# One core: the first expert's rows by one-hot products instead of lists and a gather

## The chip, the cores and the metric

One core of a Trainium2 chip. The metric is the device time of one execution in microseconds, as the median of several runs; lower is better. Engines: PE (TensorE, matrix products), DVE (VectorE), ACT (ScalarE), POOL (GpSimd) and SP (SyncE, which here only issues the loads of weights). Each works through its own instructions in their order, and they wait for each other by semaphores written out by hand.

## What is computed

One layer for 512 tokens of width 1024: a mix of retention and sparse attention, then a mixture of 32 experts, of which every token takes 4. All of it in float32. The part around the change, cut to what matters (`h` holds the 512 normalised rows; a block is up to 128 rows of one expert):

```python
logits = h @ router_w + router_b
top_vals, top_idx = lax.top_k(logits, 4)
gates = softmax(top_vals)
# the (token, k) pairs sorted by expert, each expert's list padded to blocks of 128 rows
xs = h[rows_tok].reshape(n_blocks, 128, D)
def expert_block(xb, e):
    gu = xb @ w_gu[e] + b_gu[e]            # 1024 x 2048
    gate, up = split(gu)                   # clipped at 7
    glu = gate * sigmoid(1.702 * gate)
    return ((up + 1.0) * glu) @ w_down[e] + b_down[e]
y = segment_sum(ys * rows_g, rows_tok)
```

and at the end `rms_norm(x + g2 * y)`.

## The kernel before

The tokens stand in T = 4 blocks of 128 (t = 0 to 3). After the mixing part, each block passes through these steps, which PE, DVE and ACT take turns in:

- `mixed(t, q)` on PE: output product of the mixing part, half q of the columns; `residual(t, q)` on DVE adds it to the rows `xs`.
- `normal(t)` on ACT, with `inverse(t)` on DVE: the RMS norm. The result is `xn2[:, t, :]` (tokens on partitions), the normalised rows without the shift and scale of the norm.
- `turn_rows(t)` on PE transposes them; `h2(t)` on ACT applies the scale and shift and writes `hT` (features on partitions).
- `router_logits(t)` on PE; `choose(t)` on DVE finds the 4 experts of every token and writes `hot` (one-hot over the experts for each of the 4) and their sum `hot32`.
- `counts(t)` on PE: for every token and expert, how many tokens came before it with the same expert, by a product of a triangle of ones (`after`) and of ones with `hot32`. This is the token's row in the expert's block.
- `place(t)` on DVE and `places(t)` on PE: the tables that map (block of expert, row) to (token, k), by one-hot products summed over all t.

When all four blocks are done, DVE copies the table out of PSUM (`tabT`), makes the lists of tokens and targets for the 32 experts (`lists(0, E)`), and POOL gathers the rows of expert 0 from a copy of `xn2` in DRAM into `xg` by an indirect DMA (`take_rows`, L640). PE transposes `xg` (`x_turn`, L1373), ACT applies scale and shift into `xgT` and makes `x_hi` (`x_parts`), and DVE makes `x_lo` (`x_rest`). Meanwhile a second part of the table is made, for experts with more than 128 rows (`table_in`, `table_full`, `tables_ready`, L1357 to L1366).

The loop over the experts (items i) follows. Each weight is split into a high part `e_hi` in fp32r, which ACT makes (`hi`), and a rest `e_lo`, which DVE makes (`lo`), and every product is three fp32r matmuls: hi by hi, hi by lo, lo by hi. A chunk is 128 x 2048 of weights: 8 chunks of gate/up (`gate_up`: 96 matmuls into banks 0 to 3, after 4 matmuls for the bias, L1393), then 4 chunks of down. Four chunks of `e_hi` and `e_lo` are kept (PARTS = 4), and the raw weights come into a ring of 6 slots that SP loads; a slot is free when `lo` has been made of it. The first item has only gate/up (`opening(0)`); from then on, item i's gate/up goes with item i-1's down. The rows of the next item are gathered during an item and turned after its gate/up product.

The order on each engine is written out by hand. On PE, before:

```python
places(0); counts(1); router_logits(2); turn_rows(3)
places(1); router_logits(3); counts(2); counts(3); places(2); places(3)
# table: transpose, sum, choice
x_turn(0, 0); x_turn(0, 1); opening(0)
```

Small products alternate over the banks 4, 5 and 6 of PSUM (`dbank`), `places` sums in bank 7, and the turned rows go to banks 6 and 7. `dve_taken` counts what DVE has taken out of these banks, and `dfree` waits for it.

Of the kernel before, what the change touches and what calls it, by code (L numbers as in the profile page):

```python
# [8 lines left out]
ALU = mybir.AluOpType  # L9
# [8 lines left out]
P = 128  # L18
# [78 lines left out]
def build(nc, x, c, ada_w, ada_b, norm1_g, w_in, mix_scale, w_o, norm2_g, router_w, router_b,  # L97
# [12 lines left out]
    with ctx:  # L110
# [3 lines left out]
        def sem(name):  # L114
            return ctx.enter_context(nc.semaphore(name))
# [55 lines left out]
        isq = view(4608, 2 * K, P)  # L171
        isl = view(5632, 2 * K, P)
# [134 lines left out]
        lists_ready = sem("lists_ready")  # L307
        gate_diff, gate_exp = sem("gate_diff"), sem("gate_exp")
# [34 lines left out]
        def raw(s):  # L343

            return ring[:, s * SLOT:(s + 1) * SLOT]
# [22 lines left out]
        def dbank(j):  # L368

            return bank[3] if j == D_RG + T - 1 else bank[4 + j % 3]  # L370
# [177 lines left out]
        def _(pool):  # L548
# [73 lines left out]
            done(nc.gpsimd.memset(xg, 0.0))  # L622
            pool.dma_start(g2_row, g_dram[1].partition_broadcast(P)).then_inc(last_rows_in, 16)
# [10 lines left out]
            pool.wait_ge(lists_ready, 1)  # L634
# [21 lines left out]
            take_rows(slice(0, 1))  # L656
            choose_bias(sel_g, slice(0, 1), sel_g_ready)
            choose_bias(sel_d, slice(0, 1), sel_d_ready)
            pool.wait_ge(xt_full, 2)
            pool.wait_ge(gathered, 16)  # L660
            take_rows(slice(1, 2))

            def bring(i, nxt, after):

                pool.wait_ge(g_bias_used, i + 1)
                choose_bias(sel_g, nxt, sel_g_ready)
                pool.wait_ge(xt_full, i * 2 + 4)
                pool.wait_ge(gathered, i * 16 + 32)
                take_rows(after)
# [58 lines left out]
        def _(a):  # L728
# [205 lines left out]
            normal(0)  # L934
            normal(1)
            h2(0)
            h2(1)
            normal(2)
            h2(2)
            normal(3)  # L940
            h2(3)

            def hi(period, c):

                a.wait_ge(*period.landed(c))
                if period.i is not first or c >= PARTS:
                    a.wait_ge(chunk_used, period.at(c) - (PARTS - 1))
                copy(e_hi[:, c % PARTS, :], raw(period.raw_slot(c))).then_inc(hi_ready, 1)

# [23 lines left out]
            first = 0  # L974

# [22 lines left out]
            a.wait_ge(*half_done(W_HALVES - 1))  # L998
            for c in range(PARTS):
                hi(Opening(0), c)  # L1000
# [29 lines left out]
        def _(pe):  # L1030
# [280 lines left out]
            def counts(t):  # L1311

                pe.wait_ge(hot_ready, t + 1)
                j = D_[f"c{t}"]
                dfree(j)
                for u in range(t + 1):
                    mm = pe.matmul(dbank(j)[:, 0:E], after if u == t else ones[:], hot32[:, u, :],
                                   start=(u == 0), stop=(u == t))
                mm.then_inc(dve_full, 1)

            def places(t):

                pe.wait_ge(places_ready, t + 1)
                for k in range(K):
                    n = (t % 2) * K + k
                    mm = pe.matmul(bank[7][:, 0:P], isl[:, n, :], isq[:, n, :], start=(t == 0 and k == 0),
                                   stop=(t == T - 1 and k == K - 1))
                mm.then_inc(places_used, 1)
# [27 lines left out]
            pe.wait_ge(table_in, 1)  # L1356
            pe.transpose(bank[1][:, 0:P], tabT, ident[:]).then_inc(table_full, 1)  # L1357

            pe.wait_ge(table_in, 2)
            pe.matmul(bank[2][:, 0:1], after, flag[:], start=True, stop=True).then_inc(table_full, 1)  # L1360

            pe.wait_ge(table_in, 3)
            pe.matmul(bank[4][:, 0:16], tab, sel16[:], start=True, stop=True)
            pe.matmul(bank[5][0:96, 0:16], q_mod, sel16[:], start=True, stop=True)
            pe.matmul(bank[4][0:1, 32:48], eid[:], sel16[:], start=True, stop=True)
            pe.matmul(bank[4][0:1, 48:49], ones[:, 0:1], flag[:], start=True, stop=True).then_inc(table_full, 1)  # L1366
# [18 lines left out]
            def gate_up(period):  # L1385
# [9 lines left out]
                for c in range(GU):  # L1395
# [7 lines left out]
                    mm.then_inc(chunk_used, 1)  # L1403

# [22 lines left out]
            def opening(i):  # L1427
                gate_up(Opening(i))
                pe.wait_ge(gathered, i * 16 + 32)
                for half in range(2):  # L1430
                    if i == 0:
                        pe.wait_ge(xt_taken, half + 1)
                    else:
                        pe.wait_ge(alo_ready, i * 2 + (half - 1))
                    x_turn(i + 1, half)

            def steady(i):
# [5 lines left out]
                pe.wait_ge(gathered, i * 16 + 32)  # L1443
# [11 lines left out]
            pe.wait_ge(gathered, 16)  # L1455
            pe.wait_ge(table_in, 1)
# [17 lines left out]
        def _(v):  # L1474
# [221 lines left out]

            def bias_parts():
# [22 lines left out]
            residual(3, 0)  # L1720
            place(0)
            choose(1)
            residual(3, 1)
            inverse(3)
            place(1)
            choose(2)
            choose(3)
            place(2)
            place(3)
            v.wait_ge(places_used, T)  # L1730
            nc.vector.tensor_copy(tabT, bank[7][:, 0:P]).then_inc(table_in, 1)
# [11 lines left out]
            done(nc.vector.tensor_copy(hot96[:, 0:E], hot_first[0:96, :]))  # L1743
            lists(0, E).then_inc(lists_ready, 1)
            v.wait_ge(table_full, 1)
            done(nc.vector.tensor_copy(tab, bank[1][:, 0:P]))

# [3 lines left out]
            lo(Opening(0), 0)  # L1751
            v.wait_ge(table_full, 2)
            done(nc.vector.tensor_copy(pos[:], bank[2][:, 0:1]))
            ts(sel16[:], iota_p[:, 0:16], pos[:, 0:1], flag[:, 0:1], ALU.is_equal, ALU.mult).then_inc(table_in, 1)
            tt(dgate[:], top8[:, :, 0:K], top8[:, :, 0:1].broadcast_to((P, T, K)), ALU.subtract).then_inc(gate_diff, 1)
            lo(Opening(0), 1)
# [5 lines left out]
            v.wait_ge(xn2_stored, 16 * T)  # L1762
            lo(Opening(0), 2)
            lo(Opening(0), 3)
            x_rest(0)
            v.wait_ge(gate_exp, 1)
            done(nc.vector.tensor_reduce(ss[:, 0:T], gates[:], AX.X, ALU.add))
            done(nc.vector.reciprocal(ri[:, 0:T], ss[:, 0:T]))
            tt(gates[:], gates[:], ri[:, 0:T].unsqueeze(2).broadcast_to((P, T, K)), ALU.mult).then_inc(gates_ready, 1)
# [23 lines left out]
            def opening(i):  # L1793
                period, after = Opening(i), Later(i + 1)
                for c in range(PARTS, GU):
                    lo(period, c)
# [72 lines left out]
```

## Time and profile before

| | us |
|---|---|
| median of 3 runs (lowest to highest) | 1586.02 (1584.14 to 1586.43) |
| the profiled execution | 1584.33 |
| its span, first to last instruction | 1582.2 |
| PE busy | 1486.6 (94%) |
| DVE busy | 1266.6 (80%) |
| ACT busy | 1071.5 (68%) |
| POOL busy | 373.3 (24%) |
| DMA: mean over the span | 306 GB/s |

The profile lists the instructions of one execution by engine and line of the kernel, says what ended the idle time before them, and follows the chain of waits back from the last instruction. "PEld" is the load of a stationary operand, which runs beside PE.
### The profile page before, as it was taken

How to read it: one execution, taken by the hardware profiler on the slowest of the kernel's cores; microseconds unless marked ns; L12 is line 12 of the kernel's file. 1: busy time of each engine (PE TensorE's matmuls, PEld its weight loads, DVE VectorE, ACT ScalarE, POOL GpSimd, SP SyncE). 2: the span in 40 equal slices, each digit the busy share in tenths (PEclk: the TensorE clock that was granted, in tenths of full speed). 3: DMA queues.
4: the chain of work that ended last, by engine and by line, in shares of the span. 5: the costliest groups of instructions: out<-in, count | busy, mean ns of one | idle time of the engine just before them, and what ended most of it. 6: DMA issues, size and time to landing. Idle time of an engine off the chain costs nothing.

```text
span 1582.2 us, 20827 instructions
## 1 busy us (share of the span) xinstructions
PE 1486.6 (94%) x7004; PEld 1168.6 (74%) x7004; DVE 1266.6 (80%) x1122; ACT 1071.5 (68%) x1136; POOL 373.3 (24%) x335
## 2 busy tenths in 40 slices
PE   3999988995899999999999999999999999999983
PEld 1667864454688888888888888888888888888872
DVE  1476756266798998999999999899999999998992
ACT  4342347243677788877777778888777777888871
POOL 1000010201122332222322223322233323333221
PEclk9999999995999999999999999999999999999996
DMA  9555520343699999999999999999999999999974
GB/s 332 171 173 210 209 84 1 93 193 123 261 344 377 369 377 379 355 380 368 374 362 363 376 374 374 373 371 363 375 369 375 353 370 374 377 377 374 359 267 134
DMA packets 96143, 483.96 MB, mean 306 GB/s; under 512 B 23528, under 2 KB 32848, under 8 KB 43792
## 3 DMA queue, kind: packets, MB, share of 16 engines
q1 hardware_dynamic: 83200, 450.47, 73.3%
q0 software_dynamic: 12912, 33.10, 8.8%
q8 instruction: 18, 0.29, 0.1%
q14 instruction: 13, 0.11, 0.0%
HBM read 469.34 MB, written 23.61 MB: 312 GB/s over the span
## 4 chain that ended last, share of the span: by engine, by line
PE 89%; DVE 4%; ACT 3%; DMA 2%; issue 1%; SPq 1%; POOLq 0%; DVEq 0%; POOL 0%; ACTq 0%
PE bank L1401 15%; PE bank L1400 15%; PE bank L1402 15%; PE bank L1422 7%; PE bank L1424 7%; PE bank L1423 7%; PE bank L1094 3%; PE bank L1095 3%; PE bank L1096 3%; PE bank L1283 3%; PE bank L1381 2%; PE bank L1393 2%; PE bank L1373 2%; PE bank L1051 1%; PE bank L1410 1%
## 5 line engine op out<-in xcount | busy, mean ns | idle before, releaser
L1534 DVE TENSOR_TENSOR e_lo<-ring,e_hi 128x2048 fp32r<-128x2048 f32 x384 | 868.5, 2289 | 94.4 <-ACT e_hi L738 93.9
L738 ACT ACTIVATE e_hi<-ring 128x2048 fp32r<-128x2048 f32 x384 | 728.5, 1914 | 236.4 <-PE bank L1402 235.2
L1400 PE MATMUL bank<-e_hi,x_hi 128*128 128x512 f32 x1024 | 406.1, 397 | 2.0 <-DVE e_lo L1534 2.0
L1401 PE MATMUL bank<-e_lo,x_hi 128*128 128x512 f32 x1024 | 402.8, 393 | 0.0
L1402 PE MATMUL bank<-e_hi,x_lo 128*128 128x512 f32 x1024 | 399.3, 390 | 0.0
L1400 PEld LDWEIGHTS bank<-e_hi,x_hi 128*128 128x128 f32 x1024 | 193.0, 188 | 48.7 <-DVE e_lo L1534 2.8
L1402 PEld LDWEIGHTS bank<-e_hi,x_lo 128*128 128x128 f32 x1024 | 193.0, 188 | 40.3
L1401 PEld LDWEIGHTS bank<-e_lo,x_hi 128*128 128x128 f32 x1024 | 193.1, 189 | 40.0
L1422 PE MATMUL bank<-e_hi,act_hi 128*128 128x512 f32 x512 | 208.5, 407 | 0.1
L1424 PE MATMUL bank<-e_hi,act_lo 128*128 128x512 f32 x512 | 202.1, 395 | 0.0
L1423 PE MATMUL bank<-e_lo,act_hi 128*128 128x512 f32 x512 | 201.3, 393 | 0.0
L684 POOL COPY future<-future 128x1 int32 (+1 forms) x32 | 63.4, 1983 | 369.2 <-DVE area L1790 369.2
L651 POOL COPY gidx<-routes 128x1 int32 (+1 forms) x34 | 15.3, 449 | 437.0 <-PE bank L1373 437.0
L1422 PEld LDWEIGHTS bank<-e_hi,act_hi 128*128 128x128 f32 x512 | 97.0, 189 | 24.9 <-DVE act_lo L1547 1.0
L1424 PEld LDWEIGHTS bank<-e_hi,act_lo 128*128 128x128 f32 x512 | 96.6, 189 | 22.6
L1423 PEld LDWEIGHTS bank<-e_lo,act_hi 128*128 128x128 f32 x512 | 96.9, 189 | 21.5
L741 ACT ACTIVATE area<-bank,modB,a 128x128 f32<-128x128 f32 x264 | 98.5, 456 | 19.1 <-PE bank L1373 19.1
L1493 DVE TENSOR_TENSOR w_lo<-ring,w_hi 128x1024 fp32r<-128x1024 f32 (+1 forms) x24 | 28.3, 1182 | 46.1 <-ACT w_hi L738 45.9
L645 POOL COPY sel_d<-hot 96x128 bf16 (+1 forms) x33 | 63.8, 1933 | 0.0
L686 POOL DMA_INDIRECT sum_rows<-area,future x32 | 57.5, 1798 | 10.0 <-POOL future L684 10.0
L1283 PE MATMUL bank<-ring,hT 128*128 128x512 f32 x128 | 55.9, 594 | 2.8 <-issue 1.4
L1541 DVE TENSOR_TENSOR x_lo<-area,x_hi 128x512 fp32r<-128x512 f32 x66 | 45.4, 688 | 13.5 <-ACT x_hi L738 13.5
(244 smaller groups left out, 1670.7 us busy)
## 6 DMA issues: line engine op xcount, KB each, us to landing
ring<-in_w_gu SPq DMA_DIRECT2D x256, 1024.0 KB, 8.7
ring<-in_w_down SPq DMA_DIRECT2D x128, 1024.0 KB, 7.3
ring<-in_ada_w SPq DMA_DIRECT2D x24, 1024.0 KB, 9.3
ring<-in_w_in SPq DMA_DIRECT2D x9, 1024.0 KB, 7.1
ring<-in_w_o SPq DMA_DIRECT2D x4, 1024.0 KB, 6.0
ring<-in_w_in SPq DMA_DIRECT2D x10, 256.0 KB, 6.0
sum_rows<-xs POOLq DMA_DIRECT2D x5, 512.0 KB, 4.6
xs<-in_x SPq DMA_DIRECT2D x4, 512.0 KB, 4.9
```

The lines of the kernel that those rows point to most:

```text
L645: pool.tensor_copy(sel[:], hot96[:, at].broadcast_to((96, P))).then_inc(ready, 1)
L684: pool.tensor_copy(aidx.bitcast(I32), add_i[:, before]).then_inc(aidx_ready, 1)
L738: return nc.scalar.activation(dst, src, ACT.Copy, scale=scale)
L741: return nc.scalar.activation(dst, src, ACT.Identity, scale=scale, bias=bias)
L1283: mm = pe.matmul(dbank(j)[:], hT[:, k, t * P:(t + 1) * P], w[:, k % 2, q * 512:(q + 1) * 512], start=(k == 0), stop=(k == KD - 1))
L1400: pe.matmul(bank[b][:], x_hi[:, c, :], hi, start=False, stop=False)
L1401: pe.matmul(bank[b][:], x_hi[:, c, :], lo, start=False, stop=False)
L1402: mm = pe.matmul(bank[b][:], x_lo[:, c, :], hi, start=False, stop=(c == GU - 1))
L1422: pe.matmul(bank[4 + q][:], act_hi[:, kk, :], hi, start=False, stop=False)
L1423: pe.matmul(bank[4 + q][:], act_hi[:, kk, :], lo, start=False, stop=False)
L1424: mm = pe.matmul(bank[4 + q][:], act_lo[:, kk, :], hi, start=False, stop=(kk == KD - 1))
L1534: tt(e_lo[c % PARTS][:], raw(period.raw_slot(c)), e_hi[:, c % PARTS, :].bitcast(F32), ALU.subtract).then_inc(lo_ready, 1)
```

## The change

The rows of expert 0 are selected by products from the rows in SBUF. `first_places(t)` on DVE writes a one-hot matrix (token by row of the block), and `first_rows(t)` on PE multiplies `xn2[:, t, :]` by it, summed over the four blocks in banks 6 and 7; the result comes out with the features on partitions, so there is neither a gather nor a transpose for this item. The banks are first set to zero by products of zeros. `places` moves to bank 4, and the small products after `mixed(3, 1)` use banks 3 and 5. `places(3)` and the rest of the table are put between the chunks of the first gate/up product (`beside_first`). ACT makes hi of chunks 0 and 1 before `normal(2)`; DVE makes lo of the first eight chunks at set places in its order. POOL no longer gathers for item 0; it waits for the lists only before item 1's gather.

```diff
 def dbank(j):
+    if j > D_["o31"]:
+        return bank[5 if (j - D_["o31"]) % 2 else 3]
...
@@ gpsimd @@
+nc.gpsimd.memset(zeros, 0.0).then_inc(zeros_ready, 1)
...
-pool.wait_ge(lists_ready, 1)
...
-take_rows(slice(0, 1))
+pool.wait_ge(hot_table_ready, 1)
 choose_bias(sel_g, slice(0, 1), sel_g_ready)
 choose_bias(sel_d, slice(0, 1), sel_d_ready)
-pool.wait_ge(xt_full, 2)
-pool.wait_ge(gathered, 16)
+pool.wait_ge(lists_ready, 1)
 take_rows(slice(1, 2))
...
@@ scalar @@
 normal(0)
 normal(1)
 h2(0)
 h2(1)
+a.wait_ge(*half_done(W_HALVES - 1))
+hi(Opening(0), 0)
+hi(Opening(0), 1)
 normal(2)
...
-for c in range(PARTS):
+for c in range(2, PARTS):
     hi(Opening(0), c)
 x_parts(0)
 a.wait_ge(gate_diff, 1)
 nc.scalar.activation(gates[:], dgate[:], ACT.Exp).then_inc(gate_exp, 1)
+opening(0)
 a.wait_ge(tables_ready, 1)
-opening(0)
...
@@ tensor @@
 def dfree(j):
-    if j >= 3 and j != D_RG + T - 1:
+    if j > D_["o31"]:
+        pe.wait_ge(dve_taken, j - 1)
+    elif j >= 3 and j != D_RG + T - 1:
         pe.wait_ge(dve_taken, j - 2)
 def counts(t):
-    pe.wait_ge(hot_ready, t + 1)
...
     for u in range(t + 1):
+        pe.wait_ge(hot_ready, u + 1)
 def places(t):
     pe.wait_ge(places_ready, t + 1)
+    if t == 0:
+        pe.wait_ge(dve_taken, D_["o31"] + 1)
...
+def first_rows(t):
+    pe.wait_ge(first_ready, t + 1)
+    pe.wait_ge(xn2_ready, t + 1)
+    if t == 0:
+        pe.wait_ge(zeros_ready, 1)
+        for half in range(2):
+            pe.matmul(bank[6 + half][:], ident[:], zeros[:], start=True, stop=False)
+    for half in range(2):
+        for q in range(4):
+            k = 4 * half + q
+            mm = pe.matmul(bank[6 + half][:, q * P:(q + 1) * P], xn2[:, t, k * P:(k + 1) * P],
+                           first_slots[:, t, :], start=False, stop=(t == T - 1 and q == 3))
+        if t == T - 1:
+            mm.then_inc(xt_full, 1)
...
 turn_rows(3)
 places(1)
+first_rows(0)
+first_rows(1)
 router_logits(3)
 counts(2)
 counts(3)
+first_rows(2)
+first_rows(3)
 places(2)
-places(3)
...
+def beside_first(c):
+    if c == 1:
+        places(3)
+    if c == 3:
+        table_turned()
+    if c == 4:
+        table_summed()
+    if c == 6:
+        table_chosen()
...
-x_turn(0, 0)
-x_turn(0, 1)
 pe.wait_ge(bias_ready, 1)
+opening(0)
 pe.wait_ge(tables_ready, 1)
-opening(0)
...
@@ vector @@
+def first_places(t):
+    done(nc.vector.tensor_copy(first_rank[:, t:t + 1], dbank(D_[f"c{t}"])[:, 0:1]))
+    ts(first_slots[:, t, :], iota_p, first_rank[:, t:t + 1], hot32[:, t, 0:1], ALU.is_equal,
+       ALU.mult).then_inc(first_ready, 1)
...
 v.wait_ge(late_consts, 1)
+nc.vector.tensor_copy(hot96[:, 0:E], hot_first[0:96, :]).then_inc(hot_table_ready, 1)
 residual(2, 0)
 residual(2, 1)
 choose(0)
 inverse(2)
+lo(Opening(0), 0)
 residual(3, 0)
+first_places(0)
 place(0)
 choose(1)
 residual(3, 1)
 inverse(3)
+first_places(1)
 place(1)
 choose(2)
+lo(Opening(0), 1)
 choose(3)
+first_places(2)
+first_places(3)
 place(2)
+tt(dgate[:], ...)
+x_rest(0)
+v.wait_ge(xn2_stored, 16 * T)
+lo(Opening(0), 2)
 place(3)
+lo(Opening(0), 3)
 v.wait_ge(places_used, T)
...
+lo(Opening(0), 4)
+lo(Opening(0), 5)
...
+lo(Opening(0), 6)
...
+lo(Opening(0), 7)
...
```

A wait for the counts of its block stands ahead of each `first_places`. `beside_first(c)` is called after chunk c of the first gate/up product. On DVE, `lists(0, E)` stands between `lo` of chunks 3 and 4, the table's turned and summed parts after `lo` of chunks 5 and 6, and the gates and the last lists after `lo` of chunk 7. Before, `lo` of chunks 0 to 3, `x_rest(0)` and the gates stood between and after the table steps, and `lo` of chunks 4 to 7 in `opening(0)`.

## Rows read from the trace of the kernel before

**Rows 1.** The page: granted clock in 40 slices (part 2), the commonest matmul (part 5).
```profile
PEclk9999999995999999999999999999999999999996
...
L1400 PE MATMUL bank<-e_hi,x_hi 128*128 128x512 f32 x1024 | 406.1, 397 | 2.0 <-DVE e_lo L1534 2.0
```

**Rows 2.** Stretches: length, busy time by engine (instructions), granted clock, DMA share, GB/s.
```profile
350.00:352.00 2.00, 1.02 (x8) 0.79 (x7) 1.93 (x9) 1.82 (x6) 1.36 (x3) 0.74 1.01 424
...
352.00:358.00 6.00, 6.00 (x30) 6.00 (x29) 1.91 (x10) 6.00 (x7) 0.00 (x0) 0.50 0.64 261
...
388.00:390.00 2.00, 2.00 (x9) 1.59 (x9) 0.00 (x0) 0.00 (x0) 0.00 (x0) 0.87 0.05 18
```

**Rows 3.** Chain of waits, 344 to 390 us: start, duration, what.
```profile
353.63 3.27 PE bank L1307 x16
...
370.29 7.84 DMA area<-xn_rows,gidx
...
384.42 1.86 PE bank L1393 x4
...
386.28 0.43 PE bank L1400
...
389.44 0.23 PE bank L1400
```

**Rows 4.** Timeline of PE, 296 to 420 us: start, duration, instructions, idle before.
```profile
328.13 7.13 PE L1283 MATMUL bank<-ring,hT 128*128 128x512 f32 x16 [1.36 <-DVE area L1646]
...
335.10 1.04 PE L1297 MATMUL bank<-ident,area 128*128 128x128 f32 x8
...
337.90 7.11 PE L1283 MATMUL bank<-ring,hT 128*128 128x512 f32 x16
...
344.85 1.05 PE L1326 MATMUL bank<-area 128*128 128x128 f32 x8
...
349.48 1.09 PE L1297 MATMUL bank<-ident,area 128*128 128x128 f32 x8 [1.42 <-ACT area L738]
...
351.55 2.08 PE L1326 MATMUL bank<-area 128*128 128x128 f32 x8 [0.98 <-DVE area L1694]
...
358.63 1.49 PE L1317 MATMUL bank<-routes,ones 128*128 128x32 f32 x6 [0.47 <-DVE routes L1667]
...
372.73 0.61 PE L1363 MATMUL bank<-sel,routes 128*128 128x16 f32 x2 [2.14 <-DVE sel L1754]
...
409.13 1.04 PE L1373 MATMUL bank<-ident,area 128*128 128x128 f32 x8
```

**Rows 5.** Timeline of ACT, 290 to 450 us.
```profile
326.37 2.90 ACT L741 ACTIVATE hT<-bank,modB,a 128x128 f32<-128x128 f32 x8 [9.56 <-PE bank L1297]
...
330.29 1.06 ACT L919 ACTIVATE area<-xs 128x1024 f32<-128x1024 f32 x1 [1.02 <-DVE xs L1648]
...
332.05 1.15 ACT L738 ACTIVATE area<-xs,ri 128x1024 f32<-128x1024 f32 x1 [0.29 <-DVE ri L1653]
...
352.93 7.34 ACT L738 ACTIVATE e_hi<-ring 128x2048 fp32r<-128x2048 f32 x4
...
379.33 1.50 ACT L741 ACTIVATE area<-bank,modB,a 128x128 f32<-128x128 f32 x4 [19.06 <-PE bank L1373]
```

**Rows 6.** Timeline of DVE, 330 to 450 us.
```profile
336.76 0.29 DVE L1675 TENSOR_TENSOR routes<-routes,bank 128x128 f32<-128x128 f32 x1
...
339.00 1.11 DVE L1694 TENSOR_SCALAR area<-dist,rank,tok 128x128 f32<-128x128 f32 x4
...
369.88 2.29 DVE L1534 TENSOR_TENSOR e_lo<-ring,e_hi 128x2048 fp32r<-128x2048 f32 x1
...
372.08 0.15 DVE L1753 COPY pos<-bank 128x1 f32<-128x1 f32 x1
```

**Rows 7.** Timeline of POOL, 330 to 450 us.
```profile
373.16 2.08 POOL L645 COPY sel_g<-hot 96x128 bf16<-96x128 bf16 x1
...
375.20 0.28 POOL L645 COPY sel_d<-hot 96x128 bf16<-96x128 bf16 x1
```

More of the change, by code:

```diff
@@ L170, in build @@
         lgt = view(4352, T, E)
-        isq = view(4608, 2 * K, P)
-        isl = view(5632, 2 * K, P)
+        isq = view(11264, 2 * K, P)
+        isl = view(12288, 2 * K, P)
+        first_slots = view(7680, T, P)
+        first_rank = view(8192, T)
+        zeros = view(8256, S)
         xg = view(16384, D)
@@ L933, in h2 @@
                     last.then_inc(act_taken, 1)
[L934 to L941, printed above, removed]
+            first = 0
             def hi(period, c):
@@ L949, in hi @@
                 copy(e_hi[:, c % PARTS, :], raw(period.raw_slot(c))).then_inc(hi_ready, 1)
+            normal(0)
+            normal(1)
+            h2(0)
+            h2(1)
+            a.wait_ge(*half_done(W_HALVES - 1))
+            hi(Opening(0), 0)
+            hi(Opening(0), 1)
+            normal(2)
+            h2(2)
+            normal(3)
+            h2(3)
             def x_parts(i):
@@ L1323, in places @@
                 pe.wait_ge(places_ready, t + 1)
+                if t == 0:
+                    pe.wait_ge(dve_taken, D_["o31"] + 1)
                 for k in range(K):
                     n = (t % 2) * K + k
-                    mm = pe.matmul(bank[7][:, 0:P], isl[:, n, :], isq[:, n, :], start=(t == 0 and k == 0),
+                    mm = pe.matmul(bank[4][:, 0:P], isl[:, n, :], isq[:, n, :], start=(t == 0 and k == 0),
                                    stop=(t == T - 1 and k == K - 1))
@@ L1351, in _, with table_turned, table_summed, table_chosen @@
             counts(3)
+            first_rows(2)
+            first_rows(3)
             places(2)
-            places(3)
[L1356 to L1366, printed above, removed]
+            def table_turned():
+                pe.wait_ge(table_in, 1)
+                pe.transpose(bank[5][:, 0:P], tabT, ident[:]).then_inc(table_full, 1)
+            def table_summed():
+                pe.wait_ge(table_in, 2)
+                pe.matmul(bank[5][:, P:P + 1], after, flag[:], start=True, stop=True).then_inc(table_full, 1)
+            def table_chosen():
+                pe.wait_ge(table_in, 3)
+                pe.matmul(bank[4][:, 0:16], tab, sel16[:], start=True, stop=True)
+                pe.matmul(bank[5][0:96, 0:16], q_mod, sel16[:], start=True, stop=True)
+                pe.matmul(bank[4][0:1, 32:48], eid[:], sel16[:], start=True, stop=True)
+                pe.matmul(bank[4][0:1, 48:49], ones[:, 0:1], flag[:], start=True, stop=True).then_inc(table_full, 1)
+            def beside_first(c):
[7 more added lines that the diff above has]
+                    table_chosen()
             def x_turn(i, half):
@@ L1750, in _ @@
             nc.vector.memset(flag[0:E, :], 0.0).then_inc(table_in, 1)
-            lo(Opening(0), 0)
+            lo(Opening(0), 6)
             v.wait_ge(table_full, 2)
-            done(nc.vector.tensor_copy(pos[:], bank[2][:, 0:1]))
+            done(nc.vector.tensor_copy(pos[:], bank[5][:, P:P + 1]))
             ts(sel16[:], iota_p[:, 0:16], pos[:, 0:1], flag[:, 0:1], ALU.is_equal, ALU.mult).then_inc(table_in, 1)
-            tt(dgate[:], top8[:, :, 0:K], top8[:, :, 0:1].broadcast_to((P, T, K)), ALU.subtract).then_inc(gate_diff, 1)
-            lo(Opening(0), 1)
+            lo(Opening(0), 7)
+            v.wait_ge(gate_exp, 1)
+            done(nc.vector.tensor_reduce(ss[:, 0:T], gates[:], AX.X, ALU.add))
+            done(nc.vector.reciprocal(ri[:, 0:T], ss[:, 0:T]))
+            tt(gates[:], gates[:], ri[:, 0:T].unsqueeze(2).broadcast_to((P, T, K)), ALU.mult).then_inc(gates_ready, 1)
             v.wait_ge(table_full, 3)
@@ L1761, in _ @@
             lists(E, 48).then_inc(tables_ready, 1)
[L1762 to L1769, printed above, removed]
             v.wait_ge(last_rows_in, 32)
@@ L1794, in opening @@
                 period, after = Opening(i), Later(i + 1)
-                for c in range(PARTS, GU):
+                for c in range(PARTS if i else GU, GU):
                     lo(period, c)
```

24 lines of the change are left out of this document (14 added, 10 removed).

## The prediction

> **What bounds the kernel now.** I read the page first. The loop over the experts is a chain of TensorE (PE) products: the commonest of its matmuls, 1024 of them, waited 2.0 us in all, and the granted clock is at full in every slice but slice 10 (395 to 435 us) and the ends [rows 1]. So the loop is a rigid block of PE work that ends earlier by as much as it starts earlier, and what counts is the stretch ahead of it. The stretches by engine come next [rows 2]: from 351 us the granted clock is 0.5 (the lower level, 1.2 GHz), and it comes back between 388 and 390, a little after the first gate/up product has begun. Then the chain of waits [rows 3]: router products of the last token block until 356.9; VectorE (DVE) work and PE's place sums; 7.84 us of gather; and the first gate/up product with its bias rows at 384.42. By PE's own timeline [rows 4] that product ends at 409.13, where the next rows are turned. What the change can move is this pair, 384.42 and 409.13.
>
> **The change part by part.** The old chain from the router product to the gate/up product was 384.42 - 356.90 = 27.5 us [rows 3]. I follow the new one.
>
> 1. *Before the last block.* The copy of the expert table (0.2 us) now sits on DVE ahead of residual(2,0), whose product released PE at 328.13 [rows 4]: +0.2. ScalarE (ACT) now makes hi(0) and hi(1) between h2(1), which ended at 329.27, and normal(2), which began at 330.29 [rows 5]. Four of them took 7.34, so one is 1.84 [rows 5]: normal(2) begins at 329.27 + 3.7 = 333.0, and its rows are ready 2.91 us later (330.29 to 333.20), at 335.9. PE reached the turning of these rows at 335.10, now at 335.3 [rows 4], and waits 0.6: mixed(3,1), which began at 337.90, is late by 0.7 to 0.8. lo(0), 2.29 [rows 6], follows on DVE behind the reciprocal of block 2, from 334.6 to 336.9; residual(3,0), queued behind it, frees a bank that PE needs at 338.7, so lo(0) is free (2.3 if that cover were gone).
> 2. *places(0)* moves to bank 4 and waits for residual(3,1)'s multiply: PE does nothing for about 0.7 us at 345.6, with counts(1), router_logits(2) and turn_rows(3) queued behind it. turn_rows(3) had waited 1.42 us for ACT anyway [rows 4], so this costs nothing.
> 3. *first_places(1)* on DVE: a one-column copy out of PSUM (0.15) and one 128-wide compare (1.11 / 4 = 0.28) [rows 6], with gaps 0.5 us, ahead of place(1). places(1) thus starts at 351.55 + 0.7 + 0.5 = 352.8 and, at the low clock, ends at 354.8 (2.08) [rows 4]. place(1) to place(3), 3.35 each (the first from 336.76 to the end of its compares at 340.11 [rows 6]), stay.
> 4. *New PE work ahead of router_logits(3)*, whose input ACT had ready by 352.93, where its next work, the four hi, began [rows 5], and which now waits behind it in PE's queue: two zero products of 512 columns, 4 records. A record of this kind took 6.95 / 16 = 0.43 us at full clock (337.90 to 344.85) and so 0.87 at half: 1.7 or 3.5. Then first_rows(0) and (1), 8 products of 128 columns each, 32 records like those of places: 1.05 / 8 = 0.13 at full clock, 2.08 / 8 = 0.26 at half [rows 4]: 4.2 or 8.3. The nearest rows are the gate/up product's: it ran at 0.43 a matmul from 386.28, after a stretch of short work, and at 0.23 by 389.44 [rows 3]; the grant rose between 388 and 390 [rows 2], some 4 us after its dense start at 384.42. PE is as dense here from 352.8, so I take the zeros at half and the 32 records at full: 354.8 + 3.5 + 4.2 = 362.5, then the router product, half of 3.27: its end R is 364.1, where it was 356.9. All at half: 354.8 + 3.5 + 8.3 + 3.3 = 369.9.
>    The Trainium skill (TensorE: Matmul & The Clock Gate, section "What's actually happening") says that the low clock is the default and that matmul activity releases it; by it the first case holds. The trace is not clearly with it: from 352 to 358 PE was busy without a break and the grant stayed at 0.50 [rows 2]. If that stretch is the model, the second case holds.
> 5. *From R to the start.* The last block's choose brought its counts' last step at 358.63, 1.73 after R [rows 4]; the other three steps of counts(3) now go ahead of that wait, and the last, a copy and a compare add 0.7: first_rows(2) starts at R + 2.4. Half 0 is released after 24 records: 3.1 (full) or 6.2 (half). From ACT's first affine on the rows to the bias rows were 384.42 - 379.33 = 5.1 us [rows 3, 5]; with 0.15 for the signal the start is R + 10.75 or R + 13.85. DVE's place(2) (3.4) ends at R + 6.4, before it is wanted by x_rest. The gather, the turning by transposes and the list of expert 0 leave this chain.
>    So the start is 364.1 + 10.75 = 374.85; with the clock fallen in the sparse 4 us around R, 377.95; with half throughout, 383.75.
> 6. *Inside the first gate/up product.* Old length 409.13 - 384.42 = 24.7. New on PE: places(3), 1.05 [rows 4], and the table steps, whose first pair took 0.61 at half clock [rows 4]; the ten records among them I bound by 0.5 and 2.0 and take 0.9: length 26.6. DVE must feed it: after x_rest, lo(2) 2.3, place(3) 3.3, lo(3) 2.3, the wait for places(3), about nine short copies and list steps of 0.2, lo(4), lo(5), table, lo(6), lo(7): 2.3 + 3.3 + 2.3, a wait to about 9.5, 1.8, 4.6, 1.0, 2.3, 0.5 and 2.3: lo(7) is there at start + 22, and PE wants it at about 24; lo(4), at 13.6, is wanted at about 15. No chunk is late by this, with some 1.5 us to spare. ACT's hi(4) to hi(7) wait only for used chunks, as now. Chunks 6 and 7 load earlier (their slots are freed by lo(0), lo(1)), and SP's later loads go with lo(2) on at start + 2.3, earlier in absolute time than now. The second expert's gather: list at start + 11, 7.84 us more [rows 3], needed at start + 26.6: hidden by about 7 us.
>
> **Sum.** End of the first gate/up product: 374.85 + 26.6 = 401.45 against 409.13: 7.7 us earlier; with the clock fallen around R 404.55, 4.6 earlier. Between these I take 7.0, nearer the first, because the dense products follow after only 4 us, while the fall at 351 came 6 us after the last of the wide mixed products, which ended at 344.85 [rows 2, 4]. The profiled execution took 1584.33 us (span 1582.2): 1577.3. It lies 1.7 below the median of 1586.02, so against that median I say 1579.0; the times below are on that footing.
>
> **Rivals.**
> - *Clock kept until the gate/up product.* If what follows the last products (places(2), 1 us) keeps the clock up, the cold start goes: six matmuls at 0.43 instead of 0.23 and the bias rows at 1.86 instead of about 0.95 are 2.1 us [rows 3]. Gain 9 to 10: 1576.5. For it: only 4 us of sparse work. Against: the fall at 351.
> - *Half clock throughout.* Start 383.75, and the inserted steps at half cost 0.9 more: end 411.2, a loss of 2.1: 1588; with the clock back for part of it, 1586. For it: 352 to 358 at 0.5 under a busy PE [rows 2]. Against: those were 32-column products, and these are 128 and 512 wide. About no change.
> - *The gate/up product itself runs cold (slower).* Its chunks are now separated by places(3) and the table steps, each with a wait for DVE; if the clock is not granted there, each matmul costs 0.43 instead of 0.23: 90 of 96, 18 us, less the gain of 7: 1597. It decides at 35 cold matmuls (7.0 / 0.2). For it: PE's short steps from 352 to 358 did not raise the clock [rows 2]. Against: 12 matmuls stand between any two insertions.
> - *The change only moves the wait.* If expert 1's list comes more than 7 us late, PE waits at the next turning for its gather, a microsecond for each one of lateness, and the gain is gone at 14 us: 1586. POOL's copy of a bias choice took 2.08 beside a subtraction and 0.28 otherwise [rows 7]; gidx and the gather's issue are now in that company, some 4 us, which fits in the 7.
>   The Trainium skill (SBUF — State Buffer, section "SBUF: two separate sides") says that VectorE and GpSimd share a port pair that one of them holds for a whole instruction; the trace agrees (2.08 against 0.28), and by it the gather would be two subtractions later. That raises this rival's chance, not the sum.
>
> **Chances.** Forecast 0.62; clock kept 0.08; half throughout 0.15; cold gate/up 0.08; moved wait 0.07. This kernel's times tell 0.2% (3.2 us) from no change. Faster 0.70, same 0.21 (half clock for most, and the moved wait), slower 0.09. The likeliest alone spans 4.6 to 8.5 us of gain, 1577.5 to 1581.5; from 1575.0 to 1587.0 the range takes in the first two rivals and leaves out the last mechanisms.
>
> **What would show it.** Right: four 512-column zero records ahead of the products near 355; router_logits(3) ending near 364; no gather ahead of the first gate/up product; bias rows near 375; the turning after it near 401.5; from there on the same loop. The granted clock by stretch from 352 to 378 decides between forecast and half clock. Wrong: PE waiting for DVE's lo at chunks 4 to 7, a wait for a gather at the second turning, a loop longer than before, or R beyond 366 at full clock.

## The result and the profile after

Four executions of the changed kernel gave a median of 1573.55 us (1572.61 to 1581.11) against 1585.1 before; the ratio is 0.9934 with a 95% interval of 0.9906 to 0.9962, so it is faster by 6 to 15 us. The forecast was 1579.0, with a range from 1575.0: the direction was right, the gain was larger than the range allowed. Repeated with the experiments, the kernel gave 0.9942 (0.9926 to 0.9959) and 0.9939 (0.9927 to 0.9952). The 17 executions in these series and in the single one below have a median of 1574.22, and they lie in two groups: ten from 1572.6 to 1574.9, whose mean granted clock over the whole execution is 0.980 to 0.982, and seven from 1576.1 to 1581.1, with 0.976 to 0.978 (an eighteenth on record, 1573.03 at 0.980, belongs to the first). I call them the larger and the smaller group; they are the main finding of this study.

The profiled execution of the changed kernel, 1581.11 us with a span of 1579.0, is the slowest of them. Its page shows the same loop as before, with PE's commonest matmul waiting 1.5 us in all (2.0 in [rows 1]). Of the 40 slices, counted from one, the granted clock is below 90% in the second, the seventh, the tenth and the eleventh (39 to 79, 237 to 276 and 355 to 434 us) and at the end. In the kernel before it is the tenth (356 to 396 us; the prediction puts this slice at 395 to 435) and the end:

```profile
PEclk9899998998899999999999999999999999999996
...
L1446 PE MATMUL bank<-e_hi,x_hi 128*128 128x512 f32 x1024 | 405.9, 396 | 1.5 <-DVE e_lo L1578 1.5
```

PE's timeline of that execution answers to [rows 4] (start, duration, instructions, idle before). L1292 is `mixed`, L1337 `places`, L1366 the zero products, L1370 `first_rows`, L1316 the router product, L1439 the bias rows that open the gate/up product, L1419 the turning behind it:

```profile
331.45 8.56 PE L1292 MATMUL bank<-ring,hT 128*128 128x512 f32 x16 [1.44 <-DVE area L1690]
...
356.75 2.08 PE L1337 MATMUL bank<-area 128*128 128x128 f32 x8 [1.08 <-DVE area L1738]
358.62 3.40 PE L1366 MATMUL bank<-area,ident 128*128 128x512 f32 x4
361.85 3.73 PE L1370 MATMUL bank<-area 128*128 128x128 f32 x32
365.42 1.87 PE L1316 MATMUL bank<-area,hT 128*128 128x32 f32 x16
...
369.48 6.60 PE L1370 MATMUL bank<-area 128*128 128x128 f32 x32
...
380.10 1.02 PE L1439 MATMUL bank<-area,sel_g 96*128 96x512 bf16 x4 [3.12 <-DVE x_lo L1585]
...
404.88 1.04 PE L1419 MATMUL bank<-ident,area 128*128 128x128 f32 x8
```

There is no gather ahead of the first gate/up product any more. But the execution lost time ahead of the products that the change adds, too: mixed(3,0) began 3.3 us later than before (328.13 in [rows 4]) after the same PE work, and took 8.56 instead of 7.13. Another profile of the same kernel, of 1574.05 us with a span of 1572.0, is of the larger group. The same rows:

```profile
328.91 7.13 PE L1292 MATMUL bank<-ring,hT 128*128 128x512 f32 x16 [1.44 <-DVE area L1690]
...
347.20 1.13 PE L1337 MATMUL bank<-area 128*128 128x128 f32 x8 [0.88 <-DVE area L1690]
...
353.31 1.16 PE L1337 MATMUL bank<-area 128*128 128x128 f32 x8 [1.42 <-DVE area L1738]
354.30 1.88 PE L1366 MATMUL bank<-area,ident 128*128 128x512 f32 x4
356.02 3.73 PE L1370 MATMUL bank<-area 128*128 128x128 f32 x32
359.59 1.87 PE L1316 MATMUL bank<-area,hT 128*128 128x32 f32 x16
...
363.65 3.84 PE L1370 MATMUL bank<-area 128*128 128x128 f32 x32
...
371.73 1.11 PE L1439 MATMUL bank<-area,sel_g 96*128 96x512 bf16 x4 [3.05 <-DVE x_lo L1585]
...
398.14 1.04 PE L1419 MATMUL bank<-ident,area 128*128 128x128 f32 x8
```

places(1) takes 1.16 here and 2.08 there, the zero products 1.88 and 3.40, the last 32 records 3.84 and 6.60. The same work runs at two speeds, and the stretches say why (length, busy PE, PEld, DVE, ACT, POOL with instructions, granted clock, DMA share, GB/s). First the profiled execution of 1581.11, then the one of 1574.05:

```profile
326.00:345.00 19.00, 17.56 (x76) 10.69 (x75) 15.87 (x32) 11.88 (x22) 1.06 (x2) 0.91 0.14 55
352.00:358.00 6.00, 4.61 (x32) 4.10 (x32) 4.72 (x22) 4.92 (x13) 1.58 (x3) 0.74 1.02 397
366.00:372.00 6.00, 5.61 (x38) 5.49 (x38) 3.90 (x19) 0.00 (x0) 0.00 (x0) 0.71 0.07 27
```

```profile
326.00:345.00 19.00, 17.25 (x69) 9.72 (x69) 14.92 (x39) 11.87 (x22) 1.05 (x2) 1.00 0.27 105
352.00:358.00 6.00, 4.69 (x30) 3.74 (x31) 4.85 (x13) 5.98 (x9) 0.61 (x2) 1.00 0.99 355
366.00:372.00 6.00, 2.92 (x24) 2.45 (x23) 3.35 (x9) 5.28 (x11) 0.00 (x0) 1.00 0.00 0
372.00:382.00 10.00, 10.00 (x43) 8.02 (x42) 8.04 (x20) 4.20 (x4) 0.00 (x0) 0.83 0.41 142
```

The clock falls three times on the way to the gate/up product in the one, and in the other not before that product's first matmuls (0.83 from 372 to 382). Behind the gate/up product little differs: from the turning at its end to the end of the span it is 1173.1 us before (1582.2 - 409.13), 1173.9 in the execution of 1574.05 (1572.0 - 398.14), and 1173.4 to 1174.1 in the other three profiles of the changed kernel.

### The profile page after: what moved, and what is told of

Its sections match the earlier page's. It is cut to its first block, busy times and chain, and to the rows that moved or that the text cites. A ratio compares the mean times of both kernels' runs of the same rounds, so it can differ in the third digit from the quotient of the medians.

```text
span 1579.0 us, 20954 instructions
## 1 busy us (share of the span) xinstructions
PE 1493.6 (95%) x7064; PEld 1173.2 (74%) x7064; DVE 1267.9 (80%) x1130; ACT 1071.9 (68%) x1136; POOL 372.3 (24%) x334
## 4 chain that ended last, share of the span: by engine, by line
PE 91%; ACT 3%; DVE 3%; DMA 2%; issue 1%; SPq 0%; DVEq 0%; POOLq 0%; POOL 0%; ACTq 0%
PE bank L1447 15%; PE bank L1446 15%; PE bank L1448 15%; PE bank L1470 7%; PE bank L1472 7%; PE bank L1471 7%; PE bank L1103 3%; PE bank L1104 3%; PE bank L1105 3%; PE bank L1292 3%; PE bank L1427 2%; PE bank L1419 2%; PE bank L1439 2%; PE bank L1060 1%; PE bank L1458 1%
## 5 line engine op out<-in xcount | busy, mean ns | idle before, releaser
L1292 PE MATMUL bank<-ring,hT 128*128 128x512 f32 x128 | 57.3, 606 | 2.8 <-DVE area L1690 1.4
```

Source lines behind the costliest of these rows:

```text
L1292: mm = pe.matmul(dbank(j)[:], hT[:, k, t * P:(t + 1) * P], w[:, k % 2, q * 512:(q + 1) * 512], start=(k == 0), stop=(k == KD - 1))
```

## The experiments

**Which execution is typical: the changed kernel three times more.** No edit.

> The changed kernel once more, for a second profile. The first profiled execution took 1581.11 us and the others about 1573. Theory (clock): the gain beyond the forecast comes from the granted clock around the first expert's products; a typical execution shows the last products and the start of the first gate/up product at the full clock, that product's end near 397 to 399 us, and the rest of the span as long as before (1173 us from there). Rival (loop): the product ends near 401 to 402 and the loop behind it is some 4 us shorter than before, because loads start earlier.

> The changed kernel a third time: eleven executions so far lie in two groups, near 1573.5 and near 1579, and both profiles are of the slower group, with the granted clock at 0.5 for the last 32 records of the products (6.6 us against 3.6) and fallen once in mixed(3,0) (8.6 against 7.1). Theory (clock): an execution of the faster group shows both at the full clock, places(1) and the zero products too, and the first gate/up product ending near 397.5 us; the span behind it is 1173 us in both groups. Rival (loop): the two groups differ behind the first gate/up product, and it ends near 402 in both.

> The same kernel for one more profile, with the same expectations as for the third: theory, the groups differ by the granted clock between 325 and 385 us; rival, they differ behind 400 us.

Medians 1576.94 and 1575.17 in two series of six, and 1574.05 for the single one. The profiles of the two series fell in the smaller group (1579.05 and 1578.45), and both have the fall in mixed(3,0) (8.57 and 10.16 us where 7.13 is the full clock); the first gate/up product ended at 403.38 and 403.04. In the second of them the last 32 records ran at the full clock (3.84), against the expectation: not every fall is in every execution of this group. The third profile, shown above, has no fall between 320 and 372, and the product ends at 398.14. The rival, a shorter loop, is out: the product's end differs by 4.9 to 5.2 us and the whole time by 4.4 to 5.0.

The rows of the executions of 1581.11 and 1574.05 above say where the 6.7 us between their products' ends (404.88 and 398.14) went: 2.5 were lost before mixed(3,0), 0.9 more by places(1), behind the fall in mixed(3,0), 2.4 in places(1) and the zero products, and 2.5 in the last 32 records; the gate/up product gave 1.6 back, since it ran at the full clock from its start there (24.8 us instead of 26.4). What decides in which executions the clock falls was not found, since program and data are the same. The time of arrival does not by itself: of two versions below, one began mixed(3,0) at 329.22 and took 7.13 (tables ahead), the other began it at 329.11 and took 8.57 (late hi and lo).

**Whether the kernel before has the same two cases.** No edit.

> The kernel before once more, for a second profile of it. Theory (clock): its stretch from 350 to 388 us is at half clock again, since PE has only short products and waits there; the gate/up product starts within 3 us of 384.4 and takes 24.7 us. Rival: the fall at 351 us was one execution's, and the stretch is at full clock here: the product starts 3 to 4 us earlier.

1584.35 us. PE's timeline of the second profile, answering to [rows 3, 4]:

```profile
351.67 2.08 PE L1326 MATMUL bank<-area 128*128 128x128 f32 x8 [0.97 <-DVE area L1694]
353.54 3.46 PE L1307 MATMUL bank<-area,hT 128*128 128x32 f32 x16
...
384.61 1.86 PE L1393 MATMUL bank<-area,sel_g 96*128 96x512 bf16 x4 [4.27 <-DVE x_lo L1541]
...
409.35 1.04 PE L1373 MATMUL bank<-ident,area 128*128 128x128 f32 x8
```

```profile
372.00:382.00 10.00, 3.07 (x16) 2.53 (x16) 9.20 (x16) 2.44 (x7) 4.92 (x5) 0.50 0.75 281
```

Every figure is within 0.3 us of the first profile's, and the grant is 0.50 from 352 to 382 in both. So both profiles of the kernel before have the half clock in this stretch, while the changed kernel has it in a part of it, and in some executions only. The mean granted clock of every execution on record fits: 0.967 to 0.972 before, 0.976 to 0.982 with the change.

**The clock as the cause: fill PE's waits.** Zero products whose result nobody reads, where PE waits for others; the arithmetic is untouched.

```diff
+def warm(n, b):
+    for _ in range(n):
+        pe.matmul(b[:], ident[:], zeros[:], start=True, stop=True)
...
+warm(1, bank[7])
 mixed(3, 0)
...
+warm(2, bank[7])
 places(1)
...
 first_rows(3)
+warm(1, bank[0])
 places(2)
+warm(3, bank[0])
```

> The changed kernel with idle PE time filled by zero products of 512 columns whose result nobody reads: one ahead of mixed(3,0), two ahead of places(1), four after the last products (0.87 us each at half clock, 0.43 a record; PE waits there for at least as long, but for some 0.5 us). Theory (clock): the two groups of executions, near 1573.5 and 1578.5, come from falls of the granted clock in these waits; with the waits filled the slower group goes, and the first gate/up product takes 24.8 us instead of 26.4: all executions near 1572 to 1574. Rival: the groups come from the stretches ahead of 320 us, which are not changed, or from elsewhere: the two groups stay, 5 us apart, and the median stays at 1575.

1570.61 us, five of six executions between 1570.28 and 1570.84, one at 1574.72; ratio to before 0.9911 (0.9895 to 0.9927). PE's timeline:

```profile
353.06 1.05 PE L1337 MATMUL bank<-area 128*128 128x128 f32 x8
353.95 1.88 PE L1373 MATMUL bank<-area,ident 128*128 128x512 f32 x4
...
363.30 3.84 PE L1377 MATMUL bank<-area 128*128 128x128 f32 x32
...
371.37 1.02 PE L1449 MATMUL bank<-area,sel_g 96*128 96x512 bf16 x4
...
396.21 1.04 PE L1429 MATMUL bank<-ident,area 128*128 128x128 f32 x8
```

```profile
366.00:372.00 6.00, 6.00 (x30) 3.52 (x29) 3.34 (x9) 5.63 (x12) 0.00 (x0) 1.00 0.00 0
372.00:382.00 10.00, 10.00 (x49) 8.33 (x48) 9.55 (x22) 4.17 (x4) 1.42 (x1) 1.00 0.47 161
```

The mean granted clock is 0.982 or 0.983 in the five and 0.979 in the one at 1574.72, and the gate/up product takes 24.84 us (396.21 - 371.37) where the execution at 1574.05 needed 26.41, with a grant of 0.83 at its start. More work on PE made the kernel 3 to 6 us faster, by the series that it is set against. That is the clock theory; the expected 1572 to 1574 was even too high. (A zero product of 512 columns is two records of 0.43 us, so 0.87 is its time at the full clock, not at half as the expectation has it.) Of the 3.2 us between this profile's span and that of 1574.05, 1.9 are there at the end of the gate/up product; the 1.3 behind it have no explanation here.

**How much of it the old kernel was missing.** The same filling in the kernel before, with nothing of the change.

```diff
+warm(1)
 mixed(3, 0)
...
+warm(1)
 places(1)
...
+warm(1)
 places(2)
+warm(1)
 places(3)
...
+warm(2)
 pe.wait_ge(table_in, 2)
...
+warm(2)
 pe.wait_ge(table_in, 3)
...
+warm(4)
 x_turn(0, 0)
 x_turn(0, 1)
+warm(4)
```

> The kernel before, with zero products of 512 columns (results unread) in PE's waits: one each ahead of mixed(3,0), places(1), places(2) and places(3), two each ahead of the table's sum and choice, four ahead of the turning of expert 0's rows and four behind it. Nothing of the change is in it. Theory (clock): the half clock from 351 to 388 us cost this kernel some 6 us on its chain (router_logits(3) 1.5, places 1.8, the table and the turning 1, the start of the gate/up product 2.1, less up to 1 where a zero product delays the next step): about 1579, and the change's own part, the gather and the lists off the chain, is the other half of its gain. Rival: the chain there is VectorE's and the gather's, which the clock does not touch, and PE's steps hide: 1583 to 1585.

1580.8 us, ratio 0.9975 (0.9966 to 0.9984): 4.5 us faster than the kernel before (1585.3 beside it), of the 6 expected.

```profile
351.17 1.16 PE L1330 MATMUL bank<-area 128*128 128x128 f32 x8
352.76 1.97 PE L1311 MATMUL bank<-area,hT 128*128 128x32 f32 x16 [0.42 <-ACT hT L745]
...
359.74 1.66 PE L1330 MATMUL bank<-area 128*128 128x128 f32 x8 [0.30 <-DVE area L1712]
...
363.00 1.16 PE L1330 MATMUL bank<-area 128*128 128x128 f32 x8 [0.74 <-DVE area L1712]
...
380.79 1.02 PE L1409 MATMUL bank<-area,sel_g 96*128 96x512 bf16 x4 [1.26 <-DVE x_lo L1559]
...
403.55 1.04 PE L1389 MATMUL bank<-ident,area 128*128 128x128 f32 x8
```

```profile
358.00:366.00 8.00, 6.58 (x25) 3.40 (x23) 6.27 (x26) 1.90 (x2) 0.00 (x0) 0.82 0.00 0
```

No step was held up by a zero product: places(2) and places(3) still waited 0.30 and 0.74 for VectorE behind it. But the clock was not held up throughout; it fell once more at about 357 us (0.82 from 358 to 366), and places(2) took 1.66. The mean granted clock rose to 0.979 to 0.982.

So with this filling in both kernels the change is worth 1580.8 - 1570.6 = 10 us, and the filling by itself some 4 us in each (1585.3 to 1580.8, 1574.2 to 1570.6).

**One part alone: products for the rows, but the tables ahead.** places(3), the table and all lists stand ahead of the first gate/up product, as before; x_rest(0) and lo of chunks 2 to 7 behind them.

```diff
+places(3)
+table_turned()
+table_summed()
+table_chosen()
 pe.wait_ge(bias_ready, 1)
 opening(0)
...
-                    if i is 0:
-                        beside_first(c)
```

> The products stay, but places(3) and the whole table stand ahead of the first gate/up product again, on PE and VectorE. Theory: the lists and tables cost some 15 us of VectorE time behind the last counts, so x_rest comes 7 to 9 us later, less 1.9 us of PE work that leaves the gate/up product, plus about 2 of cold clock at its start: 7 to 9 us slower than the changed kernel, about 1581. Rival: leaving out the gather and the turning is the whole gain, and the tables hide behind the product of the rows as they did behind the gather: about 1574.

1581.73 us, ratio 0.9978 (0.9968 to 0.9988). The profiled execution has the full clock from 320 to 372, like the one at 1574.05, and its PE steps take the same times up to first_rows(2), 0.3 later. Then x_rest stands behind VectorE's tables and lists, and the product starts at 380.22 instead of 371.73, 8.5 us later:

```profile
363.97 3.84 PE L1370 MATMUL bank<-area 128*128 128x128 f32 x32
...
380.22 1.86 PE L1439 MATMUL bank<-area,sel_g 96*128 96x512 bf16 x4 [3.06 <-DVE x_lo L1587]
...
405.95 1.03 PE L1419 MATMUL bank<-ident,area 128*128 128x128 f32 x8
```

The theory holds in time (1581), and in size (7 to 9) by the profiles (7.8 at the product's end, 405.95 against 398.14) and by the median of all 17 executions (7.5); against the series of the changed kernel beside it (1576.94) it is only 4.8. Replacing the gather by the products, with the lists left ahead, brings some 3 us of the 8 to 11; putting the lists beside the gate/up product brings the rest, though the gather was the longest single piece of the chain (7.84 in [rows 3]).

**Undo the early hi and lo.**

```diff
-a.wait_ge(*half_done(W_HALVES - 1))
-hi(Opening(0), 0)
-hi(Opening(0), 1)
 normal(2)
...
+lo(Opening(0), 0)
+lo(Opening(0), 1)
 x_rest(0)
```

> The early hi and lo of chunks 0 and 1 are undone: ScalarE makes all four hi after h2(3), VectorE makes lo of chunks 0 and 1 just ahead of x_rest. Theory: normal(2) starts 2.7 us earlier and the chain ahead gains 0.7; the two lo cost 0 to 1.5 us at x_rest: 1572.5 to 1574.5, as the changed kernel. Rival: VectorE is the bound at x_rest and the early pair is needed: 4 us slower, 1578.

1578.37 us (1575.47 to 1581.68), ratio 0.9957 (0.9941 to 0.9973), against 0.9942 (0.9926 to 0.9959) for the changed kernel beside it: 1.4 us slower by the medians and 2.4 by the ratios, with intervals that overlap, so between the two theories. By time and by mean granted clock (0.976 to 0.979) none of the six executions is of the larger group, and set against the smaller group alone (median 1578.95) they are no slower. Its one profile has the fall in mixed(3,0) and the last 32 records at half clock (6.61), which leaves VectorE time for both lo: the second half of x_rest still waited 0.68 for ScalarE. What the early pair is worth at full clock, and whether undoing it brings the clock falls, stays open.

**Take the zero products off the path.** They go directly behind turn_rows(3), ahead of places(1).

```diff
 turn_rows(3)
+pe.wait_ge(zeros_ready, 1)
+for half in range(2):
+    pe.matmul(bank[6 + half][:], ident[:], zeros[:], start=True, stop=False)
 places(1)
```

> The two zero products go ahead of places(1), where PE waits for VectorE anyway. Theory (clock and place): they leave the path (3.4 us at half clock) and keep the clock up: 3 to 5 us faster than the changed kernel, about 1569. Rival: it is the zero products that bring the clock back; without them there the products of blocks 0 and 1 run at half clock and cost 3.9 us more: no faster than the changed kernel, about 1573.

1574.18 us (1572.64 to 1576.43), ratio 0.9932 (0.9918 to 0.9945): not told apart from the changed kernel, so my 1569 was wrong. Of the rival only the time is right: the products of blocks 0 and 1 ran at the full clock.

```profile
352.93 1.05 PE L1337 MATMUL bank<-area 128*128 128x128 f32 x8
353.82 3.74 PE L1370 MATMUL bank<-area 128*128 128x128 f32 x32
...
361.45 5.46 PE L1370 MATMUL bank<-area 128*128 128x128 f32 x32
...
397.56 1.04 PE L1419 MATMUL bank<-ident,area 128*128 128x128 f32 x8
```

Here the last 32 records took 5.46, because the clock fell in them, and the product ended at 397.56, 0.6 ahead of the 398.14 above; 0.5 of this was there at mixed(3,0) already (328.39 against 328.91). Where the clock stays up the zero products cost only 1.9 us, and 1.6 of them were lost again in the last 32 records.

**Fill the wait for the router's choice, and start mixed(3,0) earlier.** Both on top of the early zero products: first the order, then the residuals.

```diff
 places(1)
+router_logits(3)
+counts(2)
 first_rows(0)
 first_rows(1)
-router_logits(3)
-counts(2)
 counts(3)
```

> Zero products ahead of places(1), and router_logits(3) and counts(2) ahead of the products of blocks 0 and 1, which then lie beside choose(3). Theory: PE has dense work while VectorE chooses, so the clock stays up for all products, and about 1 us of waiting goes: 1 to 3 us faster than with early zeros alone (1574.2), about 1572. Rival: counts(3) now waits behind 32 records, and what choose(3) hides is lost again: no faster than 1574.

1575.17 us (1569.08 to 1576.58), ratio 0.9938 (0.9924 to 0.9951): no faster in the median, and spread over 7.5 us. The profile is of the fastest execution, with all products at the full clock and the gate/up product from 369.38 to 394.25, so the product ends 3.9 us earlier than in the changed kernel where the clock holds. Two of the six have a mean granted clock of 0.981 (1569.08 and 1571.16), the four from 1575.07 on 0.977 to 0.979: the order gains where the clock stays up, but it did not keep the clock up, which the theory had promised, and by the median it missed.

```diff
@@ scalar @@
+normal(2)
+h2(2)
 a.wait_ge(*half_done(W_HALVES - 1))
 hi(Opening(0), 0)
 hi(Opening(0), 1)
-normal(2)
-h2(2)
...
@@ bias_parts @@
 done(nc.vector.tensor_copy(b_part[64:96, :], b_raw[64:96, :]))
+residual(2, 0)
 done(tt(b_raw[64:96, :], b_raw[64:96, :], b_part[64:96, :], ALU.subtract))
+residual(2, 1)
...
@@ vector @@
-residual(2, 0)
-residual(2, 1)
 choose(0)
 inverse(2)
-lo(Opening(0), 0)
...
 choose(1)
+lo(Opening(0), 0)
```

> As the one before, and residual(2,0) and residual(2,1) go between the bias parts on VectorE, so that mixed(3,0) need not wait 1.4 us for its bank; hi of chunks 0 and 1 goes behind h2(2), lo(0) behind choose(1). Theory: mixed(3,0) starts 1.4 us earlier and the clock does not fall in it (another 1.4 in some executions): 1.5 to 3 us faster than the one before, about 1570. Rival: the wait only moves to block 2's normal on ScalarE or to residual(3,1): the same time.

1568.35 us (1566.87 to 1572.34), ratio 0.9907 (0.9891 to 0.9922): 7 us faster than the one before it, more than the 1.5 to 3 expected. mixed(3,0) starts behind the turning without a wait and takes 7.03:

```profile
325.81 1.07 PE L1306 MATMUL bank<-ident,area 128*128 128x128 f32 x8
326.72 7.03 PE L1292 MATMUL bank<-ring,hT 128*128 128x512 f32 x16
...
366.61 1.02 PE L1439 MATMUL bank<-area,sel_g 96*128 96x512 bf16 x4 [2.83 <-DVE x_lo L1585]
...
393.07 1.04 PE L1419 MATMUL bank<-ident,area 128*128 128x128 f32 x8
```

The 1.4 us wait ahead of it is gone. This profile's span is only 2.2 us shorter than that of the one before it, where the clock held on the way to the gate/up product too; the rest of the 7 is that three of five executions have a mean granted clock of 0.982 or 0.983 here (up to 1568.35), so that the median lies among them, where only two of six had 0.981. Which of the three moves did it is not separated. The other two (1571.73 and 1572.34) have 0.979, so falls of the clock are left. Zero products after the last products, on top of this (`warm(1, bank[0])`, `places(2)`, `warm(3, bank[0])`, as above):

> The version with the residuals between the bias parts (1568.35), and four zero products of 512 columns after the last products, so that PE is busy until shortly before the first gate/up product. Theory (clock): that product starts at the full clock and is 1.6 us shorter (24.8): about 1567. Rival: the products delay places(2) and the bias rows by 0.5 to 1 us, and the clock was up there anyway: 1568.5 to 1569.

1568.28 us (1566.84 to 1569.06), ratio 0.9893 (0.9877 to 0.9909): the same median, with a spread of 2.2 instead of 5.5 us and a mean granted clock of 0.980 to 0.983 in all five executions. The time is nearer the rival's than the 1567 of the theory; the narrower spread speaks for the clock, though with five executions in each only weakly. These two versions, not told apart by their medians, are the fastest, some 6 us below the changed kernel.

## Why the prediction was wrong, by its steps

1. *Before the last block*: right. In the execution at 1574.05 the turning of block 2 waited 0.3 us (0.6 forecast). mixed(3,1) began 1.3 us later than before instead of 0.7 to 0.8, since this execution was 0.7 late already at the router product ahead of the stretch (324.69 against 324.00).
2. *places(0)*: right. 0.88 us of waiting for residual(3,1) (0.7), taken back ahead of turn_rows(3).
3. *first_places and places(1)*: the start was right (353.31, forecast 352.8), the duration was not: 1.16, not 2.08.
4. *The zero products and the first 32 records*: **this step failed.** It took the half clock of [rows 2] over to the changed kernel and put the zero products at 3.5; they took 1.88 in the profile of the larger group, and 3.40, 3.41 and 2.51 in the three of the smaller. The 32 records were right (4.2 forecast, 3.73). R, the end of the router product, came at 361.5 instead of 364.1: the zero products took 1.8 less than forecast by their starts, places(1) 1.0 less and the records 0.6 less, against 0.5 by which places(1) began later and 0.3 in the router product.
5. *From R to the start*: right. 2.2 us to first_rows(2) (2.4), and the start at R + 10.3 (10.75 at full clock).
6. *Inside the gate/up product*: right. 26.41 us (26.6); lo of all chunks in time; the list of expert 1 ready 10.8 us after the start (11). POOL's steps were slowed as the fourth rival had it, by about 4 us (2.18 against 0.18 for the copy, 2.85 against 1.06 for the issue), and hid, since the turning at 398.14 waited for nothing:

```profile
382.51 2.18 POOL L658 COPY gidx<-routes 128x1 int32<-128x1 int32 x1 [22.50 <-DVE future L1807]
384.97 2.85 POOL L647 DMA_INDIRECT area<-xn_rows,gidx  x1 [0.28 <-POOL gidx L658]
```

The sum of the first case was an end at 401.45. It came at 398.14, 3.3 earlier: 2.6 by R, 0.5 between R and the start, 0.2 in the product. I had also stepped down from 7.7 to 7.0 of gain, towards a case with a fallen clock, and 7.0 + 0.7 + 3.3 = 11.0 is 409.13 - 398.14. In times, the forecast for this execution was 1577.3 and it took 1574.05, 3.3 less; of the 5.45 us between 1579.0 and the median of 1573.55, 1.7 more are my step from the profile to the median of 1586.02 (the kernel before had 1585.1 here), and 0.5 is that this execution lies above the median.

In the profiles of the smaller group the gain at the product's end is 4.3, 5.8 and 6.1 us (404.88, 403.38 and 403.04), in or near what I gave as the likeliest span of 4.6 to 8.5. That is luck in part. The half clock in places(1) and the zero products came there as forecast; but in the execution of 1581.11 places(1) began 4.0 us later than forecast, in good part behind the fall in mixed(3,0) and delays ahead of it, and the gate/up product took 24.8 us instead of 26.6, without the start at half clock. The end, 404.88, lies beside the 404.55 of my case with the clock fallen around R because these errors offset each other; the start, 380.10, is 2.2 behind that case's 377.95.

What I missed is in the rows I had. In the kernel before, the clock fell at about 351, when PE had had only short steps and waits since 344.85. I moved places(0) and the steps behind it by 0.7 us and more, and did not ask whether the fall, too, would come at another time or not at all. For the 32 records I did ask, for the step ahead of them I did not. The rival that the clock is kept up had 0.08 and was priced for the start of the gate/up product only, the one place where the profile of the larger group does run partly at half clock (0.83 from 372 to 382). Of the other rivals none came in the four profiles: PE did not run at half clock through the product, none had the half clock throughout the stretch, and no gather was waited for.

The sentence of the Trainium skill on the clock (TensorE: Matmul & The Clock Gate, section "What's actually happening"), by which the low clock is the default and activity releases it, agrees with these runs: with PE's waits filled by zero products the grant was 1.00 from 326 to 398 us in the changed kernel, and in the kernel before, where it had been 0.50 from 352 to 382, it was 0.82 to 1.00. Busy PE beside a low grant stands in the rows as well: from 352 to 358 in [rows 2], which I held against the sentence, and for 6.60 us in the last 32 records of the execution of 1581.11. Both stretches lie behind a fall; the rows say no more of them.

## What to carry to other kernels

Where a chain of short steps decides, price every PE step at both clocks, and ask for each clock fall in the old trace whether the change moves it; a range must then hold both cases, not a value between them. One profile shows one of them: look at the spread of the times first, and take a second profile where the times lie in two groups. In three of four profiles of the changed kernel a fall of the clock in the wide products behind a wait of 1.4 us cost 1.4 to 3.0 us more; dummy products that fill such waits are a cheap test.

## What was not expected of the hardware

Products of an all-zero operand count for the granted clock: with seven of them in the waits the grant was 1.00 in every stretch from 326 to 398 us of the profile, though one execution of six still had a lower clock over the whole (0.979). About 4 us were gained both with the change (1570.61 against 1574.22) and, by a like filling, without it (1580.8 against 1585.3). And the same program on the same data ran about 5 us apart from execution to execution, with the granted clock lower in each of the longer ones (0.976 to 0.978 against 0.980 to 0.982).
